# The rows of an expert's list placed over the partitions in another order

## The chip, the cores and the metric

The kernel runs on one core of a Trainium2 chip, as one program with one launch. The metric is the device time in microseconds of one execution, the median of the runs shown. The engines are named as the profile names them: PE multiplies matrices (PEld is its loading of weights, which overlaps), DVE and ACT work on vectors, POOL issues the indirect transfers, SP issues the plain ones. The transfers of both run on the core's 16 DMA engines.

## What is computed

Two decoder layers over 512 positions of width 1024, in float32. Each has a mixer (layer 0: state-space groups beside a convolution module; layer 1: sparse attention), a norm, a mixture of experts, and a norm. The change lies in the mixture of experts, which both layers have:

```
scores = sigmoid(x @ router_w)                       # 512 x 64
idx = top 8 of scores + router_b; gate = normalized scores * 2.5
for each expert e:                                   # 64 experts, width 256
    xb = the rows of x that chose e
    y  = (silu(xb @ w_gate[e]) * (xb @ w_up[e])) @ w_down[e] * gate
routed[token] += y;   out = routed + shared expert
```

512 x 8 = 4096 rows go to 64 experts, 64 to an expert on the mean.

## The kernel before

`moe_layer` runs once per layer. After the router it cuts every expert's rows into lists: a large list has up to 128 rows, a small one up to 64. The lists fill **slots**, and four slots make a **round**: slots 0 and 1 hold a list of up to 128 rows each, slots 2 and 3 a list of up to 64 each. A round has three **steps**: k = 0 and k = 1 run one slot each over all 128 partitions; k = 2 is *paired* and runs slot 2 on partitions 0 to 63 and slot 3 on partitions 64 to 127. One more step stands ahead of the first round. With the reference's inputs each layer has 16 rounds.

Which rows a step takes is worked out on the chip. `posb` holds, for each token and slot, the token's place in that slot's list, from 1. `one_hot` compares it on DVE with a row of the constants (`slotno`, which is partition number + 1) and so makes a matrix with a one where token and partition belong together. `slot_list` multiplies it on PE with `entry`, which gives each partition its token's number, the row to write and the gate; `take_list` turns them into the indices `idx` (and later `rows`). A partition without a row gets an index beyond the bounds, and the transfer skips it.

POOL's queue then brings the rows: `gather` (L337) is an indirect transfer from `h_dram` into `xg[k]`, one row of 1024 floats to a partition, and `send` (L352) an indirect transfer of the results `y[k]` into `y_dram`, where each token has 8 rows of its own. On PE a step is `rows_transposes` (L464), `gate_up` (L482 for one slot, L485 paired), `hidden_transposes` (L495) and `down` (L515, paired L518). The order is written out by hand: in the loop at L633 the gate and up projection of the next step runs ahead of the down projection of this one, so that L482 of a round's first step stands before L518 of the round before.

SP's queue brings the expert weights, 2 MB for gate and up (`load_gu`, L196) and 1 MB for down (`load_dn`, L199) a slot, spread evenly over the partitions. There is one buffer per slot, so a load is issued when PE has read the slot's last weights: `gate_up_free` and `down_free` (L301 to L307) wait for `gu_done` and `dn_done`. SP works in order, so slot 0's gate-and-up load of the next round stands behind the two down loads that wait for L518. `gate_up` waits for the load through `gu_landed`.

After the last round SP loads the written rows of `y_dram` back (L295), and `row_sums` adds them up by token on PE (L526, L534) and DVE. The last two steps are not written out: `where_last_steps_go` makes a matrix from their token numbers, whatever partitions they stand on.

The constants are one table in DRAM, made on the host by `constant_table`. Its first 128 columns are loaded first; the rest (L1256) is the last of the first loads.

Of the kernel before, what the change touches and what calls it, by code (L numbers as in the profile page):

```python
# [17 lines left out]
P = 128  # L18
SEQ, D, NT = 512, 1024, 4
# [4 lines left out]
HP = P // 2  # L24
# [37 lines left out]
class Chain:  # L62
# [5 lines left out]
    def mark(self, instruction):  # L68
        instruction.then_inc(self.sem, 1)
        self.count += 1  # L70
        return self.count
# [19 lines left out]
def moe_layer(nc, g, w, layer, out=None):  # L91

    with Part(nc, f"moe{layer}") as s:
# [5 lines left out]
        c = g.c  # L99
# [17 lines left out]
        hot = s.sb("hot", [P, NT, P], BF16)  # L117
        hot2 = [s.sb(f"hot2_{h}", [P, NT, P], BF16) for h in range(2)]
# [94 lines left out]
        def step_no(t, k):  # L213

            return STEPS * t + k + 1

        def slot(t, k):

            return 0 if type(t) is int and t < 0 else SLOTS * t + k + 1
# [5 lines left out]
        def begun(n):  # L225

            return type(n) is not int or n > 0

        def paired(t, k):

            return k == STEPS - 1 and not (type(t) is int and t < 0)
# [537 lines left out]
        def _(dve):  # L769
# [37 lines left out]
            def one_hot(t, k):  # L807
                b = step_no(t, k)
                if begun(b):
                    dve.wait_ge(list_done, b)  # L810
                if not paired(t, k):
                    dve.tensor_tensor(hot[:], c["slotno"].unsqueeze(1).to_broadcast([P, NT, P]),
                                      posb[:, :, ds(slot(t, k), 1)].to_broadcast([P, NT, P]), ALU.is_equal).then_inc(hot_ready, 1)
                else:
                    for h in range(2):
                        last = dve.tensor_tensor(hot2[h][:, :, HP * h:HP * h + HP], c["slotno"][:, 0:HP].unsqueeze(1).to_broadcast([P, NT, HP]),
                                                 posb[:, :, ds(slot(t, k) + h, 1)].to_broadcast([P, NT, HP]), ALU.is_equal)
                    last.then_inc(hot_ready, 1)

# [57 lines left out]
            for a, b in ((0, NT - 1), (NT - 1, NT)):  # L877
                dve.wait_ge(scores_ready, 1 if a == 0 else 2)
                link(dve.tensor_tensor(biased[:, a:b, :], scores[:, a:b, :], rb[:].unsqueeze(1).to_broadcast([P, b - a, E]), ALU.add))
                for i in range(a, b):  # L880
                    last = mark(dve.max(top[:, i, :], biased[:, i, :]))
                dve.wait_ge(dve_steps.sem, last)
                for i in range(a, b):
                    last = mark(dve.match_replace(rest[:, i, :], top[:, i, :], biased[:, i, :], -3e38))
# [13 lines left out]
            for i in range(NT):  # L898
                last = dve.tensor_scalar(gate[:, i, :], gate[:, i, :], ginv[:, i:i + 1], ROUTE_SCALE, ALU.mult, ALU.mult)
# [42 lines left out]
            dve.tensor_copy(entry[:, :, 0:NBT, 8], gleft).then_inc(tables, 1)  # L942
            dve.wait_ge(tables, TABLES)
            one_hot(-1, 2)
            take_list(-1, 2)
            one_hot(0, 0)
            shared_sum(0)
            take_list(0, 0)
            one_hot(0, 1)
            keep(-1, 2)  # L950
            shared_hidden(2)
# [78 lines left out]
def constant_table():  # L1030

    p, q = np.arange(P), np.arange(NBT)
    half = HD // 2
    inv = np.float32(10000.0) ** (-np.arange(half, dtype=np.float32) / np.float32(half))
    ang = np.arange(SEQ, dtype=np.float32)[None, :] * inv[p % half][:, None]
    ends = np.arange(32) * CSTRIDE + CLEN - 1
    t = np.arange(NT)[None, :, None] * P + p[:, None, None]
    parts = {
        "ident": np.eye(P), "upto": p[:, None] <= p[None, :], "ones": np.ones((P, P)), "negones": -np.ones((P, P)),
        "rowno": np.repeat(p[:, None], P, 1), "slotno": np.repeat(p[None, :] + 1, P, 0),  # L1040
        "thresholds": np.where((p == FIRST)[:, None], np.tile(np.concatenate([[-1.0], np.arange(1, 4) * P]), 2)[None, :],
                               np.concatenate([np.arange(4) * P + HP, np.arange(4) * P])[None, :]),
        "aslot": np.repeat(np.where(q < 2, 1 - q, np.where((q - 1) % SLOTS < 2, 1 + (q - 1) // SLOTS * 2 + (q - 1) % SLOTS, -1e6))[None, :], P, 0),
        "bslot": np.repeat(np.where((q == 0) | ((q - 1) % SLOTS < 2), -1e6, (q - 1) // SLOTS * 2 + (q - 1) % SLOTS - 2)[None, :], P, 0),
        "tokhi": np.arange(NT)[None, :] * P + p[:, None] // 16 * 16, "toklo": np.repeat(p[:, None] % 16, NT, 1),
        "rowhi": (np.arange(NT)[None, :] * P + p[:, None] // 16 * 16) * TOPK, "rowlo": np.repeat(p[:, None] % 16, NT, 1) * TOPK - 1,
        "negtrash": -(SEQ * TOPK + p[:, None]),
        "cos": np.cos(ang), "sin": np.sin(ang) * np.where(p[:, None] % HD < HD // 2, 1.0, -1.0),
        "causal": np.concatenate([np.zeros((P, (NT - 1) * P)), np.where(p[None, :] > p[:, None], 1e30, 0.0)], axis=1),
        "cmpmask": np.where(ends[None, None, :] > t, 1e30, 0.0).reshape(P, -1),  # L1050
        "anycmp": (p[:, None] >= CLEN - 1),
    }
    table = np.concatenate([np.asarray(v, np.float32) for v in parts.values()], axis=1)
    at, where = 0, {}
    for k, v in parts.items():
        where[k] = (at, at + v.shape[1])
        at += v.shape[1]
    return np.ascontiguousarray(table), where
# [1252 lines left out]
```

## Time and profile before

| | us |
|---|---|
| median of 3 runs | 2029.78 |
| lowest and highest run | 2027.98, 2032.41 |
| span of the profiled execution, first to last instruction | 2022.2 |
| PE busy in it | 1949.2 |
| DVE, ACT, POOL busy in it | 748.4, 407.9, 393.0 |

The profile is of one execution. Its span has no launch around it, which is why it lies below the median of the runs. Waits are put down to what came last before an instruction could start. Lines of PE matmuls overlap one another, so the mean time of one (0.6 us) is more than the pace at which they follow (0.44 us). Loads on SP's queue and indirect transfers on POOL's are counted from their issue to their landing.

### The profile page before, as it was taken

The numbers are of one execution on the slowest core, as the hardware profiler recorded it, in microseconds if no ns is written. First come the engines' busy times: TensorE is split into PE (matmuls) and PEld (weight loads), VectorE is DVE, ScalarE is ACT, GpSimd is POOL, SyncE is SP. The second block draws the span as 40 slices with busy tenths as digits, with TensorE's granted clock in tenths as the row PEclk, the third lists the DMA queues.
The fourth block names the chain that finished last, engine by engine and source line by source line (L and its number), as shares of the span: only waits on it lengthen the run. The fifth ranks groups of instructions, "written<-read, shape, count | busy, mean of one in ns | idle before, by whom it ended". The sixth has DMA issues, their size and how long they took to land. (4 is left out here: it accounts for less than half of the span.)

```text
span 2022.2 us, 26516 instructions
## 1 busy us (share of the span) xinstructions
PE 1949.2 (96%) x8550; PEld 974.8 (48%) x8550; DVE 748.4 (37%) x1957; ACT 407.9 (20%) x905; POOL 393.0 (19%) x385
## 2 busy tenths in 40 slices
PE   8998999999999999998999999999999999999997
PEld 4453544444444444444447666554444444444443
DVE  4863442222222222245443775352222222222227
ACT  3113111111111111111002775021111111111111
POOL 0003001111111111100111998200111111111110
PEclk9999999999999999998999999999999999999999
DMA  7266957999999999977500000965999999999977
GB/s 245 60 135 244 364 206 310 398 414 400 414 398 383 398 398 404 403 312 318 116 35 1 1 2 23 418 240 218 389 401 407 411 412 390 401 408 417 380 317 326
DMA packets 118833, 602.57 MB, mean 298 GB/s; under 512 B 38668, under 2 KB 42764, under 8 KB 80496
## 3 DMA queue, kind: packets, MB, share of 16 engines
q1 hardware_dynamic: 91120, 535.72, 67.3%
q0 software_dynamic: 27648, 65.99, 8.3%
q8 instruction: 40, 0.66, 0.1%
q14 instruction: 25, 0.20, 0.0%
HBM read 544.08 MB, written 92.27 MB: 315 GB/s over the span
## 5 line engine op out<-in xcount | busy, mean ns | idle before, releaser
L482 PE MATMUL moe_bank<-moe_weights,moe_xgT 128*128 128x512 f32 x1024 | 462.1, 605 | 16.8 <-DMA moe_weights<-in_ex_weights 16.4
L482 PEld LDWEIGHTS moe_bank<-moe_weights,moe_xgT 128*128 128x128 f32 x1024 | 191.7, 192 | 236.9 <-issue 219.2
L849 DVE TENSOR_TENSOR moe_hid<-moe_sil,moe_bank 128x256 f32<-128x256 f32 x98 | 41.3, 421 | 664.7 <-ACT moe_sil L704 664.7
L352 POOL DMA_INDIRECT y<-moe_xy,moe_rows x94 | 95.0, 1011 | 922.5 <-DVE moe_idx L829 539.4
L515 PE MATMUL moe_bank<-moe_weights,moe_hidT 128*128 128x512 f32 x512 | 230.5, 593 | 0.0
L485 PE MATMUL moe_bank<-moe_weights,moe_xgT 128*64 128x512 f32 x512 | 226.6, 595 | 0.0
L485 PE MATMUL moe_bank<-wide,moe_xgT 128*64 128x512 f32 x512 | 226.6, 595 | 0.0
L704 ACT ACTIVATE moe_sil<-moe_bank 128x256 f32<-128x256 f32 x98 | 37.7, 384 | 663.7 <-PE moe_bank L482 462.4
L857 DVE TENSOR_SCALAR moe_xy<-moe_bank,moe_sgate 128x512 f32<-128x512 f32 x98 | 73.6, 751 | 208.0 <-PE moe_bank L515 138.5
L337 POOL DMA_INDIRECT moe_xy<-h,moe_idx x98 | 100.2, 1022 | 251.6 <-issue 197.3
L515 PEld LDWEIGHTS moe_bank<-moe_weights,moe_hidT 128*128 128x128 f32 x512 | 92.5, 191 | 93.4 <-issue 93.4
L485 PEld LDWEIGHTS moe_bank<-moe_weights,moe_xgT 128*64 128x64 f32 x512 | 67.5, 137 | 128.8 <-issue 127.9
L464 PEld LDWEIGHTS moe_bank<-const_sb,moe_xy 128*128 128x128 f32 x784 | 99.8, 191 | 57.3 <-issue 50.9
L716 ACT ACTIVATE moe_xy<-moe_bank,moe_sgate 128x512 f32<-128x512 f32 x98 | 67.4, 687 | 290.9 <-PE moe_bank L515 190.7
L518 PE MATMUL moe_bank<-moe_weights,moe_hidT 128*64 128x512 f32 x256 | 116.6, 598 | 2.0 <-ACT moe_hidT L708 2.0
L518 PE MATMUL moe_bank<-wide,moe_hidT 128*64 128x512 f32 x256 | 116.7, 598 | 0.0
L391 PE MATMUL moe_bank<-wide,xT 128*128 128x512 f32 x256 | 112.2, 594 | 4.4 <-PEq L48 4.4
L464 PE MATMUL moe_bank<-const_sb,moe_xy 128*128 128x128 f32 x784 | 105.9, 278 | 0.1
L391 PEld LDWEIGHTS moe_bank<-wide,xT 128*128 128x128 f32 x256 | 47.7, 190 | 60.9 <-issue 60.9
L842 DVE COPY moe_xgT<-moe_bank 128x512 f32<-128x512 f32 x98 | 67.8, 692 | 8.1 <-PE moe_bank L464 7.6
L697 ACT ACTIVATE moe_xgT<-moe_bank 128x512 f32<-128x512 f32 x98 | 58.5, 597 | 52.8 <-PE moe_bank L464 52.8
L485 PEld LDWEIGHTS moe_bank<-wide,moe_xgT 128*64 128x64 f32 x512 | 67.5, 137 | 0.0
(406 smaller groups left out, 2474.3 us busy)
## 6 DMA issues: line engine op xcount, KB each, us to landing
moe_weights<-in_ex_weights SPq DMA_DIRECT2D x96, 2048.0 KB, 19.6
moe_weights<-in_ex_weights SPq DMA_DIRECT2D x96, 1024.0 KB, 18.2
wide<-in_ex_weights SPq DMA_DIRECT2D x34, 2048.0 KB, 23.3
wide<-in_ex_weights SPq DMA_DIRECT2D x34, 1024.0 KB, 15.2
y<-moe_xy SPq DMA_DIRECT2D x8, 4096.0 KB, 28.2
moe_weights<-y SPq DMA_DIRECT2D x16, 1024.0 KB, 19.3
wide<-y SPq DMA_DIRECT2D x8, 1024.0 KB, 14.2
odd_win<-in_od_w_in_heads SPq DMA_DIRECT2D x1, 4288.0 KB, 20.4
```

What stands on the lines that cost most here:

```text
L337: pool.indirect_dma_start(out=xg[k], out_offset=None, in_=h_dram[0:SEQ, :], in_offset=IndirectOffsetOnAxis(ap=idx[k][:, 0:1], axis=0), bou ...
L352: pool.indirect_dma_start(out=y_dram[:, :], out_offset=IndirectOffsetOnAxis(ap=rows[k][:, 0:1], axis=0), in_=y[k], in_offset=None, bounds_ ...
L391: mm = pe.matmul(bout[n % 4][:, :], g.xT[:, k, i * P:(i + 1) * P], g.wide[:, k, h * 512:(h + 1) * 512], start=(k == 0), stop=(k == KC - 1))
L464: mm = pe.transpose(bX[n // 4][:, (n % 4) * P:(n % 4 + 1) * P], xg[k].rearrange("t (k c) -> t c k", c=KC)[:, n, :], c["ident"])
L482: mm = pe.matmul(bG[:, :], xgT[:, n, :], wgu[j][:, :, n, :], start=(n == 0), stop=(n == KC - 1))
L485: mm = pe.matmul(bG[HP * h:HP * h + HP, :], xgT[:, n, HP * h:HP * h + HP], wgu[2 + h][:, :, n, :], start=(n == 0), stop=(n == KC - 1))
L515: mm = pe.matmul(bY[half][:, :], hidT[:, n, :], wdn[j][:, n, cols], start=(n == 0), stop=(n == HC - 1))
L518: mm = pe.matmul(bY[half][HP * h:HP * h + HP, :], hidT[:, n, HP * h:HP * h + HP], wdn[2 + h][:, n, cols], start=(n == 0), stop=(n == HC - 1))
L697: act.activation(xgT[:, 0:4, :].rearrange("p k t -> p (k t)"), bX[0][:, :], ACT.Copy).then_inc(xT_a, 1)
L716: act.activation(y[k][:, 0:512], bY[0][:, :], ACT.Copy, scale=sgate[k][:, 0:1]).then_inc(y_a, 1)
L842: dve.tensor_copy(xgT[:, 4:8, :].rearrange("p k t -> p (k t)"), bX[1][:, :]).then_inc(xT_v, 1)
L857: dve.tensor_scalar(y[k][:, 512:1024], bY[1][:, :], sgate[k][:, 0:1], None, ALU.mult).then_inc(y_v, 1)
```

## The change

The table of constants gets two rows more, `fullno` and `halfno`, repeated over the partitions, and `one_hot` compares with these in place of `slotno`. `fullno` gives each of the 128 partitions the place in the list that it takes, for an unpaired step; `halfno` gives the same for the 64 partitions of a half, for a paired step. Written out, the n-th row of a list (n from 0) stood on partition n; now it stands on a partition p with 8*(p>>6) + ((p>>2)&7) = n mod 16, so that rows 0 to 15 stand in sixteen different sets of eight partitions (set 0 is the partitions 0 to 3 and 32 to 35), rows 16 to 31 again, and so on. In a paired step a half has eight such sets, and its n-th row stands in set n mod 8. The same rows are gathered, multiplied and written, each to its own place in `y_dram`. The instructions of every engine are the same in kind, shape, number and order; only the load of the constants (L1256) is wider, 2776 columns in place of 2584.

```diff
@@ one_hot
                 if not paired(t, k):
-                    dve.tensor_tensor(hot[:], c["slotno"].unsqueeze(1).to_broadcast([P, NT, P]),
+                    dve.tensor_tensor(hot[:], c["fullno"].unsqueeze(1).to_broadcast([P, NT, P]),
                                       posb[:, :, ds(slot(t, k), 1)].to_broadcast([P, NT, P]), ALU.is_equal).then_inc(hot_ready, 1)
                 else:
                     for h in range(2):
-                        last = dve.tensor_tensor(hot2[h][:, :, HP * h:HP * h + HP], c["slotno"][:, 0:HP].unsqueeze(1).to_broadcast([P, NT, HP]),
+                        last = dve.tensor_tensor(hot2[h][:, :, HP * h:HP * h + HP], c["halfno"].unsqueeze(1).to_broadcast([P, NT, HP]),
                                                  posb[:, :, ds(slot(t, k) + h, 1)].to_broadcast([P, NT, HP]), ALU.is_equal)
@@ constant_table
     t = np.arange(NT)[None, :, None] * P + p[:, None, None]
+    in_engine = (p & 3) + ((p >> 5) & 1) * 4
     parts = {
...
+        "fullno": np.repeat((16 * in_engine + 8 * (p >> 6) + ((p >> 2) & 7) + 1)[None, :], P, 0),
+        "halfno": np.repeat((8 * in_engine + ((p >> 2) & 7) + 1)[None, :HP], P, 0),
```

## Rows read from the trace of the kernel before

**Rows 1.** The page: busy time, share of the span, instructions of each engine.

```profile
PE 1949.2 (96%) x8550; PEld 974.8 (48%) x8550; DVE 748.4 (37%) x1957; ACT 407.9 (20%) x905; POOL 393.0 (19%) x385
```

**Rows 2.** Who PE waited for: us in total, times, longest.

```profile
PE moe_bank L482 <- DMA moe_weights<-in_ex_weights: 16.4, 13, 2.0
...
PE moe_bank L526 <- DMA wide<-y: 2.5, 2, 1.5
...
PE moe_bank L526 <- DMA moe_weights<-y: 1.0, 2, 0.5
```

**Rows 3.** Stretches: length, busy PE, PEld, DVE, ACT, POOL, PE clock, DMA share, GB/s.

```profile
343.30:520.80 177.50, 177.50 (x715) 82.57 (x712) 44.96 (x141) 29.11 (x61) 30.48 (x30) 1.00 0.99 406
520.80:854.40 333.60, 324.07 (x1283) 150.35 (x1280) 81.52 (x258) 53.20 (x110) 55.00 (x55) 0.99 0.97 399
1425.50:1603.00 177.50, 177.50 (x715) 82.57 (x712) 44.88 (x141) 29.12 (x61) 30.49 (x30) 1.00 0.99 405
1603.00:1898.30 295.30, 288.44 (x1142) 133.79 (x1138) 71.63 (x225) 46.66 (x97) 48.77 (x48) 0.99 0.98 402
...
378.80:414.30 35.50, 35.50 (x148) 16.52 (x144) 9.00 (x29) 5.82 (x13) 6.10 (x6) 1.00 1.00 415
595.50:632.70 37.20, 37.20 (x143) 17.11 (x143) 7.86 (x23) 5.10 (x11) 5.50 (x6) 0.95 0.93 379
```

**Rows 4.** The chain that ended last, layer 1: start us, us, what.

```profile
1603.12 6.97 PE moe_bank L482 x16
...
1618.23 20.70 DMA moe_weights<-in_ex_weights
...
1654.25 22.28 DMA moe_weights<-in_ex_weights
1676.58 8.83 PE moe_bank L482 x16
```

**Rows 5.** The timeline of PE: start us, us, instruction, [idle before <- releaser].

```profile
558.00 6.28 PE L482 MATMUL moe_bank<-moe_weights,moe_xgT 128*128 128x512 f32 x14 [1.57 <-DMA moe_weights<-in_ex_weights]
...
1638.98 7.13 PE L482 MATMUL moe_bank<-moe_weights,moe_xgT 128*128 128x512 f32 x16 [0.36 <-DMA moe_weights<-in_ex_weights]
...
1676.58 8.83 PE L482 MATMUL moe_bank<-moe_weights,moe_xgT 128*128 128x512 f32 x16 [1.94 <-DMA moe_weights<-in_ex_weights]
```

**Rows 6.** DMA issues, 308 to 558 us, then 558 to 854: KB, us to landing.

```profile
moe_weights<-in_ex_weights SPq DMA_DIRECT2D x21, 2048.0 KB, 16.2
...
moe_weights<-in_ex_weights SPq DMA_DIRECT2D x24, 2048.0 KB, 21.2
moe_weights<-in_ex_weights SPq DMA_DIRECT2D x24, 1024.0 KB, 22.6
...
y<-moe_xy,moe_rows POOLq DMA_INDIRECT x24, 10.7
moe_xy<-h,moe_idx POOLq DMA_INDIRECT x24, 14.9
```

**Rows 7.** The page: DMA queue, packets, MB, share of 16 engines.

```profile
q0 software_dynamic: 27648, 65.99, 8.3%
```

**Rows 8.** The page: DMA issues of the whole span.

```profile
moe_xy<-h,moe_idx POOLq DMA_INDIRECT x98, 14.7
y<-moe_xy,moe_rows POOLq DMA_INDIRECT x94, 10.6
const_sb<-in_const_table SPq DMA_DIRECT2D x1, 1292.0 KB, 17.3
```

**Rows 9.** The one-hot tile's instructions: ns lowest, median, highest, first and last start.

```profile
L812 DVE TENSOR_TENSOR moe_hot<-const_sb,moe_posb x68: 679/681/692, 274.3 to 1942.4; 128x512 bf16<-128x512 f32 x68
L816 DVE TENSOR_TENSOR moe_hot<-const_sb,moe_posb x64: 413/417/420, 284.2 to 1931.0; 128x256 bf16<-128x256 f32 x64
```

**Rows 10.** The chain again, at the end of layer 1.

```profile
1958.69 5.70 DMA y<-moe_xy,moe_rows
```

## The prediction

> **What bounds the kernel now.** I read the page's busy table first: PE is busy 96% of 2022.2 us, everything else below 50%, so a gain has to come out of PE's idle time or out of time in which PE runs slowly [rows 1]. The table of who waited for whom gives PE's idle time by cause. The largest entry is L482, the gate and up projection of an unpaired step, waiting 16.4 us for expert weights, 13 times and never over 2.0 us; no wait of PE for a gathered row stands in it [rows 2].
>
> Then I cut the two MoE loops into rounds (a round is three steps: two unpaired, one paired; four experts' weights, 16 rounds a layer). The stretches show two regimes [rows 3]. In each layer the second to the sixth round take 177.5/5 = 35.5 us with PE busy all the time: PE's own pace. From the seventh on rounds are longer: nine in layer 0 take 333.6 us, eight in layer 1 take 295.3 us. Over PE's pace that is 333.6 - 9 x 35.5 = 14.1 us and 295.3 - 8 x 35.5 = 11.3 us, together 25.4 us. It is made of the 16.4 us of waiting and of what follows a wait: four late rounds (one is shown) have PE's clock at 0.95 on the mean, 0.05 x 37.2 = 1.9 us each, 7.4 us in all. The chain shows one of them: an L482 step takes 6.97 us in the ordinary case, and 8.83 us behind the 1.94 us wait of 1676.58; in that round the clock was at its half level (1.2 of 2.4 GHz) for part of the time [rows 4, 5].
>
> What makes the weights late? The chain names it: slot 0's gate-and-up load is issued at 1618.23 or 1654.25 and lands 20.70 and 22.28 us later, just behind the moment PE wants it [rows 4]. Up to 558 us the same kind of load took 16.2 us at the median, afterwards 21.2 us [rows 6]: a backlog grows over some seven rounds until the head start is used up, and from then on each round pays. But in a late round the 16 DMA engines are only 0.93 busy on the mean and move 379 GB/s, while a clean round reaches 1.00 and 415 GB/s [rows 3]. A load lands when the last of its engines is done; so late loads beside a mean of 0.93 mean that some engines are behind and others idle.
>
> **The change part by part.** *Which rows go where.* Skipped rows move nothing: the software queue moved 65.99 MB, or 65.99e6/4096 = 16,111 rows of D x 4 = 4096 bytes [rows 7], not the 192 x 128 that its 98 gathers and 94 scatters [rows 8] could name. A list is shorter than its places, so where its rows stand decides which partitions carry traffic. I evaluated the reference's router on its inputs: lists of 16 to 137 rows, mean 64. Placed one after another from partition 0 (and, in a paired step, from 0 and 64), the partitions 0 to 63 are full and 64 to 127 half empty. The new formula gives the n-th row to the set 8*(p>>6) + ((p>>2)&7) = n mod 16, sixteen sets of eight partitions. Counted by these sets, the fullest one (set 0) gets 376 and 370 rows over the 16 rounds of the two layers before, 23.3 a round, and 272 and 278 after, 17.2 a round; the mean is 15.7 and stays; the emptiest goes from 5.1 and 6.3 to 14.1 and 14.2.
>
> That a set is one engine's share is the change's premise; no row of the trace names engines. The Trainium skill (DMA: Bandwidth & Descriptors, The descriptor swizzle) gives this same formula for a transfer to 128 partitions; the 0.93 beside late loads agrees with uneven engines, but does not show which.
>
> *What a round costs an engine.* Four slots of 2048 + 1024 KB [rows 6] are 12.58 MB, 786 KB for each of 16 engines; each row adds 4.1 KB for the gather and 4.1 KB for the scatter. Set 0 before: 786 + 24 x 8.19 = 983 KB in a full round. If that engine never rests in a late round of 37.2 us, its rate is 983/37.2 = 26.4 GB/s. It fits the onset: 37.2 - 35.5 = 1.7 us a round, over seven rounds 11.9 us of head start, and the first late steps stand at 558.00 and 1638.98 us, seven rounds into each loop [rows 5]. A lower end for the rate is a sixteenth of 415 GB/s, 25.9.
>
> After: 786 + 17.2 x 8.19 = 927 KB, 35.1 us at 26.4 GB/s: under PE's 35.5. At 25.9 it is 35.8 us, 0.3 too long, 16 x 0.3 = 4.8 us in a layer, and the 11.9 us of head start cover that. The worst run of rounds (layer 1, with 21, 21 and 22 rows) costs 36.3, 36.3 and 36.6 us, 2.7 us over PE's pace together, covered as well. I take 26.4, as it comes from late rounds, and hence no L482 wait at all: **25.4 us gone**, bounds 20 (a few waits left at the ends of the loops, one clock drop each) and 25.4. What is late next is PE itself; a load that lands in 16 us, where 20.7 us was just too late, has 4 us to spare.
>
> *The one-hot compares* read other columns of the same constant tile with the same shapes and counts (68 of 681 ns, 64 of 417 ns) [rows 9]; no instruction is added, removed or moved on any engine. Cost nothing; were each a tenth slower, DVE (37% busy [rows 1]) would hide it, and uncovered it would be some 7 us, in 132 places of which PE waits for none now [rows 2].
>
> *The constant table* grows by 192 columns, 98 KB: 0.24 us at 406 GB/s, in a load that takes 17.3 us [rows 8] and whose first reader waits for stores that are issued later. Between 0 and 0.24 us; I take 0.
>
> *Gathers and scatters.* A transfer also waits for its fullest engine: at most 8 rows before, about 5 after. The gathers' 14.9 us and scatters' 10.7 us at the median [rows 6] should shrink by a few us. PE never waits for them, except at the end of a layer, where the last scatter (5.70 us) releases the loads of the stored rows and L526 then waits, 3.5 us over both layers [rows 2, 10]. Three to eight rows on an engine become three; between 0 and 1 us, I take 0.4.
>
> **Sum.** 25.4 + 0.4 = 25.8 us off the profiled 2022.2 us span: 1996.4. The median of the runs, 2029.78, lies 7.6 us above that span, and I leave that as it is: 2029.8 - 25.8 = **2004.0 us**.
>
> **The rivals.** (1) *A roof on all engines together.* The late stretches move 399 and 402 GB/s, the clean ones 406 and 405 [rows 3]; if 400 were what memory gives, a balanced round of 16 x (786 + 15.7 x 8.19) KB = 14.6 MB would take 36.6 us, 1.1 over PE's pace; 16 x 1.1 - 11.9 = 5.7 us late in each layer, 7.6 with one clock drop. 15 of the 25 us would stay: 2019 us. Against it: 415 GB/s in a whole clean round, and less, not more, traffic in the late rounds. Chance 0.07.
>
> (2) *The change doesn't do what it says.* If software transfers give each engine eight neighbouring partitions, the first 64 places of the new order are partitions 0 to 31 and 64 to 95: four neighbours on each side are as full as before, 24 rows a round, and the time stays at 2029.8 us. For it: no row names engines. Against it: nothing in the trace either way. Chance 0.07.
>
> (3) *The emptiest engines become the bound, and it is slower.* Sets 12 to 15 carry few rows now, so a slower engine among them would be hidden. Set 15 rises from 786 + 5.7 x 8.19 = 833 to 786 + 14.2 x 8.19 = 902 KB a round. It decides from 902/37.2 = 24.2 GB/s downwards, 8% under the others; at 24.0 GB/s its 833 KB take 34.7 us today, unseen, and its 902 KB 37.6 us: 16 x 2.1 - 11.9 = 21.7 us late in each layer in place of 12.7, 2048 us. Against it: a clean round with share 1.00 and 415 GB/s leaves little room for an engine 8% slower. Chance 0.04. The Trainium skill (DMA: Bandwidth & Descriptors, Latency and other measured facts) speaks for this rival: it lists engines 7 and 15 as usually slower than the rest. No row here shows single engines.
>
> **How the numbers follow.** The forecast has 0.82, with a range of its own from 2001 to 2008 us (runs of before spread by 4 us, and up to 5 us of waits may stay). Rival 1 has 0.07 and is a gain too; rival 2 has 0.07; rival 3 has 0.04. Faster by over 0.2% (4 us, about what a measurement of this kernel can tell from no change): 0.89; within it 0.07; slower 0.04. Range for 8 in 10: 2000 to 2014 us, the forecast's own with half-way forms of rival 1.
>
> **What would show it.** Right: every round at 35.5 us to the end of both loops, no L482 wait for weights, the clock at 1.00 throughout, slot loads that land in some 16 us in late rounds too, gathers well under 14.9 us. Rival 1: the share near 1.00 and waits left in the last rounds. Rival 2: rows as before. Rival 3: waits that begin before the seventh round, with a share far below 1. The prediction would also be wrong if PE's pace of 35.5 us itself changed.

## The result and the profile after

The changed kernel takes 1998.03 us at the median of 5 runs (1997.1 to 2001.2), the kernel before 2029.78 us (2027.08 to 2032.65, 5 runs). The ratio is 0.9853, 95% interval 0.9837 to 0.9869: 1.5% faster, 31.7 us. The forecast was 25.8 us and 2004.0, with a range that ends at 2000: the sign was right, the gain too small, and the time lies outside the range.

The profiled execution of the changed kernel spans 1999.4 us; its own time is 2001.2, so 1.8 us lie around the span. First PE's waits, as in [rows 2] (us in total, times, longest), without the lines of the mixers:

```profile
PE moe_bank L464 <- DMA moe_xy<-h,moe_idx: 2.2, 2, 1.5
PE moe_bank L518 <- ACT moe_hidT L708: 1.9, 2, 1.0
...
PE moe_bank L482 <- DVE moe_xgT L842: 0.4, 2, 0.2
```

L482 no longer waits for weights at all, and L526's 3.5 us for the stored rows are gone as well. A small wait is new: 2.2 us for gathered rows. The same stretches of the loops as in [rows 3] (length, busy time of PE, PEld, DVE, ACT, POOL, PE's clock, DMA share, GB/s):

```profile
345.70:523.20 177.50, 177.50 (x716) 82.57 (x712) 44.30 (x141) 29.09 (x61) 30.38 (x30) 1.00 1.00 412
523.20:842.80 319.60, 319.60 (x1285) 148.74 (x1281) 79.71 (x253) 52.41 (x109) 54.68 (x54) 1.00 1.00 412
1413.90:1593.00 179.10, 177.60 (x715) 82.60 (x712) 44.43 (x141) 29.12 (x61) 30.39 (x30) 1.00 0.99 404
1593.00:1877.80 284.80, 284.13 (x1141) 132.19 (x1137) 71.06 (x225) 46.55 (x97) 48.60 (x48) 1.00 1.01 416
```

The nine rounds of layer 0 that took 333.6 us take 319.6, which is 9 x 35.5: PE is busy in all of it, at full clock. The eight of layer 1 take 284.8 in place of 295.3; the 0.8 us over 8 x 35.5, and 1.6 us in the stretch before, are the new wait. The loads land sooner (the DMA issues from 558 to 842 us, as in [rows 6]):

```profile
moe_weights<-in_ex_weights SPq DMA_DIRECT2D x24, 2048.0 KB, 11.8
moe_weights<-in_ex_weights SPq DMA_DIRECT2D x24, 1024.0 KB, 11.6
...
y<-moe_xy,moe_rows POOLq DMA_INDIRECT x24, 10.1
moe_xy<-h,moe_idx POOLq DMA_INDIRECT x24, 12.6
```

A slot's gate-and-up load lands in 11.8 us where it took 21.2, and as soon in the late rounds as in the early ones (11.9 up to 558 us). The prediction expected some 16. Gathers went from 14.9 to 12.6 us, scatters only from 10.7 to 10.1. Nothing else of note moved; the constants' load and the one-hot compares cost what they did (page and tile, as in [rows 8, 9]):

```profile
const_sb<-in_const_table SPq DMA_DIRECT2D x1, 1388.0 KB, 17.5
```

```profile
L812 DVE TENSOR_TENSOR moe_hot<-const_sb,moe_posb x68: 679/681/691, 276.8 to 1921.9; 128x512 bf16<-128x512 f32 x68
L816 DVE TENSOR_TENSOR moe_hot<-const_sb,moe_posb x64: 412/416/419, 286.7 to 1910.6; 128x256 bf16<-128x256 f32 x64
```

The two profiled executions differ by only 2022.2 - 1999.4 = 22.8 us, the medians by 31.7. That gap is what the first experiment is about.

### The profile page after: what moved, and what is told of

It is laid out like the page before. It is cut to its first block and busy times, and to the rows that moved or that the text cites. A ratio compares the mean times of both kernels' runs of the same rounds, so it can differ in the third digit from the quotient of the medians.

```text
span 1999.4 us, 26516 instructions
## 1 busy us (share of the span) xinstructions
PE 1945.0 (97%) x8550; PEld 974.1 (49%) x8550; DVE 745.1 (37%) x1957; ACT 407.6 (20%) x905; POOL 392.1 (20%) x385
## 5 line engine op out<-in xcount | busy, mean ns | idle before, releaser
L482 PE MATMUL moe_bank<-moe_weights,moe_xgT 128*128 128x512 f32 x1024 | 455.0, 597 | 0.4 <-DVE moe_xgT L842 0.4
L482 PEld LDWEIGHTS moe_bank<-moe_weights,moe_xgT 128*128 128x128 f32 x1024 | 189.4, 190 | 214.8 <-issue 214.8
L485 PE MATMUL moe_bank<-moe_weights,moe_xgT 128*64 128x512 f32 x512 | 226.6, 595 | 0.0
L485 PE MATMUL moe_bank<-wide,moe_xgT 128*64 128x512 f32 x512 | 226.6, 595 | 0.0
L485 PEld LDWEIGHTS moe_bank<-moe_weights,moe_xgT 128*64 128x64 f32 x512 | 67.5, 137 | 128.9 <-issue 127.9
L842 DVE COPY moe_xgT<-moe_bank 128x512 f32<-128x512 f32 x98 | 67.7, 691 | 10.1 <-PE moe_bank L464 9.6
L485 PEld LDWEIGHTS moe_bank<-wide,moe_xgT 128*64 128x64 f32 x512 | 67.5, 137 | 0.0
## 6 DMA issues: line engine op xcount, KB each, us to landing
moe_weights<-in_ex_weights SPq DMA_DIRECT2D x96, 2048.0 KB, 11.9
moe_weights<-y SPq DMA_DIRECT2D x16, 1024.0 KB, 16.4
```

The lines of the kernel that those rows point to most:

```text
L482: mm = pe.matmul(bG[:, :], xgT[:, n, :], wgu[j][:, :, n, :], start=(n == 0), stop=(n == KC - 1))
L485: mm = pe.matmul(bG[HP * h:HP * h + HP, :], xgT[:, n, HP * h:HP * h + HP], wgu[2 + h][:, :, n, :], start=(n == 0), stop=(n == KC - 1))
L842: dve.tensor_copy(xgT[:, 4:8, :].rearrange("p k t -> p (k t)"), bX[1][:, :]).then_inc(xT_v, 1)
```

## The experiments

Theory A is that of the prediction: in the loops only the load of the fullest engine over a round counts, against PE's 35.5 us and a head start of 11.9 us.

**The kernel before once more** (`e1_before_again`, no edit).

> The kernel before, unchanged, profiled a second time. The predicted gain of 25.4 us was read from one execution with a span of 2022.2 us; the measured one is 31.7 us at the median. Theory A (that execution was a quick one of its kind, and the 7.6 us between its span and the median were mostly lateness, not launch): a kernel's time lies some 1.8 us over its span in every run, spans lie between 2025 and 2031 us, and this profile shows more than 25.4 us of rounds over PE's 35.5 us pace, 27 to 34. Rival B (the extra gain lies outside the two loops): the rounds again add up to 25 us over the pace, and the rest of the span differs from that of the changed kernel by some 6 us.

Measured: 2029.78 us (12 runs), ratio 1.0007 (0.9994 to 1.002), profiled span 2031.5. Here and in 17 runs of the kernel before beside it, the time is the span + 1.8 us, and times go from 2022.0 to 2034.0. So the execution behind the prediction, 2022.2 + 1.8 = 2024.0, was a quick one; that half of theory A holds. The other half does not. The stretches of this profile, early and late rounds of each layer:

```profile
344.90:522.40 177.50, 177.50 (x716) 82.57 (x713) 44.68 (x141) 29.14 (x61) 30.39 (x30) 1.00 0.99 407
522.40:856.20 333.80, 321.04 (x1285) 149.37 (x1281) 81.11 (x258) 53.24 (x110) 54.96 (x55) 1.00 0.97 399
1432.90:1646.90 214.00, 213.10 (x859) 99.13 (x855) 53.84 (x169) 34.99 (x73) 36.46 (x36) 1.00 0.98 404
1646.90:1907.20 260.30, 251.18 (x1001) 116.77 (x997) 63.04 (x197) 40.85 (x85) 42.52 (x42) 0.99 0.98 400
```

333.8 - 9 x 35.5 = 14.3 and 260.3 - 7 x 35.5 = 11.8: 26.1 us of lateness, not 27 to 34; near the 25.4 of [rows 3]. It is made up differently, of 21.9 us of waits (there 16.4) and one drop of the clock in place of four. So the loop term does not depend much on the execution, and rival B is nearer: the rest lies outside the loops. Part of it is the mixer of layer 1, where PE's clock differs. The stretch from the end of layer 0 to the start of layer 1's out projection, in this execution:

```profile
941.00:1265.00 324.00, 309.90 (x2043) 190.63 (x2043) 166.69 (x528) 123.96 (x378) 155.10 (x146) 0.96 0.14 41
```

and in the changed kernel's:

```profile
928.00:1246.00 318.00, 305.97 (x2043) 189.10 (x2043) 165.16 (x527) 123.36 (x375) 155.08 (x146) 0.97 0.15 41
```

The change touches nothing there, and in the execution of [rows 1] the kernel before had 0.97 too.

**Only the unpaired steps** (`e2_full_only`).

```diff
-c["halfno"].unsqueeze(1)
+c["slotno"][:, 0:HP].unsqueeze(1)
```

> Only the unpaired steps have the new order, the paired ones keep the old. Theory A (what counts is how much the fullest engine has to carry over a round, against 11.9 us of head start): the fullest set carries 18.5 rows a round in place of 17.2, 938 KB, 35.5 us at 26.4 GB/s; the backlog never passes 5 us, so no wait for weights, and the time is that of the whole change, ratio 0.985 to 0.987. Rival C (each transfer counts for itself, by its own fullest engine): two thirds of the gain, ratio 0.990, and waits left.

Measured: 1999.9 us, ratio 0.9858 (0.9831 to 0.9886); no wait for weights, late rounds of layer 0:

```profile
521.80:841.40 319.60, 319.60 (x1285) 148.75 (x1282) 79.92 (x253) 52.41 (x109) 54.74 (x54) 1.00 1.00 412
```

The whole gain, with a third of the transfers as uneven as before. The interval just excludes rival C's 0.990.

**Only the paired steps** (`e3_half_only`).

```diff
-c["fullno"].unsqueeze(1)
+c["slotno"].unsqueeze(1)
```

> Only the paired steps have the new order. Theory A: the fullest set carries 22.0 rows a round in place of 23.3; the backlog reaches 11.9 us at the tenth or eleventh round in place of the seventh, and 11 us of lateness remain of 25, a few more with drops of the clock: ratio 0.992 to 0.994. Rival C (each transfer counts for itself): a third of the gain, ratio 0.995. In the profile, theory A wants clean rounds of 35.5 us up to the tenth.

Measured: 2010.42 us, ratio 0.9908 (0.9887 to 0.9929). No round is late by weights before the eighth of layer 0 and the ninth of layer 1 (the seventh in both layers before); from there on:

```profile
558.40:849.10 290.70, 285.34 (x1141) 132.75 (x1137) 72.61 (x229) 47.35 (x98) 48.60 (x48) 1.00 0.98 403
...
1675.00:1928.80 253.80, 249.60 (x1003) 116.10 (x999) 63.72 (x199) 41.39 (x86) 42.52 (x42) 1.00 0.99 405
```

290.7 - 8 x 35.5 = 6.7 and 253.8 - 7 x 35.5 = 5.3: 12.0 us of lateness where 11 were expected. The onset is one or two rounds earlier than the tenth, and a late round loses less, 0.8 us in place of the 1.1 that 22.0 rows give at 26.4 GB/s: the two misses cancel in the total. Less load on the fullest engine moves the onset and takes half of the lateness, as a backlog does. The time is a little better than expected (0.992 to 0.994): at the median 19.0 us are gained, of which the loops show 25.4 - 12.0 = 13.4. The profiled execution took 2019.2 us, the other five 2009.3 to 2012.9 at a higher granted clock (0.990 to 0.993, against 0.988), so the rest most likely lies with the clock and not with the rows.

**Half a turn for every second list** (`e6_half_turn`).

```diff
-"fullno": np.repeat((16 * in_engine + 8 * (p >> 6) + ((p >> 2) & 7) + 1)[None, :], P, 0),
+"fullno": np.repeat(((p + HP) % P + 1)[None, :], P, 0),
...
-c["fullno"].unsqueeze(1)
+c["fullno" if k == 1 else "slotno"].unsqueeze(1)
...
-c["halfno"].unsqueeze(1)
+c["slotno"][:, 0:HP].unsqueeze(1)
```

> The old order everywhere, but the second unpaired step of a round (k = 1) begins its list at partition 64 in place of 0. Every single transfer is then as uneven as before (7.9 rows on its fullest set at the mean, 6.0 with the whole change), but over a round the two lists fill each other's gaps: 19.6 rows on the fullest set in place of 23.3, 947 KB, 35.9 us at 26.4 GB/s. Theory A: the backlog stays below 10 us of the 11.9, so no wait or one or two at the end of layer 1; ratio 0.985 to 0.988, gathers still take over 14 us. Rival C (each transfer counts for itself): no gain, ratio 0.998 to 1.000.

Measured: 1998.24 us, ratio 0.9848 (0.9825 to 0.9872): all of the gain, though each transfer is as uneven as before. Its late rounds and its loads from 556 to 840 us:

```profile
520.50:840.10 319.60, 319.60 (x1285) 148.76 (x1281) 80.23 (x253) 52.50 (x109) 54.68 (x54) 1.00 1.00 412
...
1587.50:1871.60 284.10, 284.10 (x1143) 132.25 (x1139) 71.50 (x225) 46.68 (x97) 48.60 (x48) 1.00 1.00 415
```

```profile
moe_weights<-in_ex_weights SPq DMA_DIRECT2D x24, 2048.0 KB, 15.3
...
moe_xy<-h,moe_idx POOLq DMA_INDIRECT x24, 13.7
```

The load takes 15.3 us, between the 11.8 of the whole change and the 21.2 of before, and PE does not notice. Rival C has fallen: what counts is whether a round is balanced; the single transfer does not decide whether PE waits. (Gathers took 13.7 us, not over 14.)

**Eights of neighbours** (`e4_eights`).

```diff
-"fullno": np.repeat((16 * in_engine + 8 * (p >> 6) + ((p >> 2) & 7) + 1)[None, :], P, 0),
-"halfno": np.repeat((8 * in_engine + ((p >> 2) & 7) + 1)[None, :HP], P, 0),
+"fullno": np.repeat((16 * (p & 7) + (p >> 3) + 1)[None, :], P, 0),
+"halfno": np.repeat((8 * (p & 7) + (p >> 3) + 1)[None, :HP], P, 0),
```

> The n-th row of a list goes to the eights of neighbouring partitions in turn: partitions 8j to 8j+7 are one share, j = n mod 16 (n mod 8 in a half). It tells apart which partitions share an engine. Theory A (the sets of the change's formula, 0 to 3 with 32 to 35 and so on): a list of 64 rows then fills eight whole sets, every other one, and leaves eight empty; the fullest set carries 23.4 and 23.2 rows a round, as before the change; ratio 0.998 to 1.002, waits for weights from the eighth round. Rival 2 of the prediction (an engine has eight neighbouring partitions): this is the order that spreads the rows, no wait, ratio 0.985.

Measured: 2030.19 us, ratio 0.9993 (0.9981 to 1.0005). PE's wait:

```profile
PE moe_bank L482 <- DMA moe_weights<-in_ex_weights: 23.0, 17, 2.0
```

Its late rounds begin with the sixth in layer 0, one before the kernel before, and with the seventh in layer 1; they lose 369.3 - 10 x 35.5 = 14.3 and 332.9 - 9 x 35.5 = 13.4 us. An even spread over eights of neighbours gains nothing: they are not an engine's share. The sets of four and four, 32 apart, fit every run here. The Trainium skill (DMA: Bandwidth & Descriptors, The descriptor swizzle) gives the formula of these sets for a transfer to 128 partitions; the indirect transfers of this kernel agree with it, by the ratios 0.9853 for the change and 0.9993 for these eights.

**The old order reversed** (`e5_reversed`).

```diff
+"fullno": np.repeat((P - p)[None, :], P, 0),
+"halfno": np.repeat((HP - p)[None, :HP], P, 0),
```

> The old order turned round: the n-th row stands on partition 127 - n (in a half on 63 - n), so that set 15, the emptiest before, is now the fullest, with 23.0 and 22.6 rows a round. Theory A with equal engines: 971 to 975 KB a round, 36.9 us at 26.4 GB/s, waits from the eighth or ninth round on, some 20 of the 25 us of lateness, ratio 0.996 to 1.000. Rival 3 of the prediction (an engine among the last ones is slower): at 5% slower 38.7 us a round, 16 x 3.2 - 11.9 = 39 us late in each layer in place of 12.7, ratio 1.02 or more, and waits that begin at the fourth or fifth round.

Measured: 2022.97 us, ratio 0.9954 (0.9938 to 0.9971). The late rounds:

```profile
520.60:852.00 331.40, 322.60 (x1285) 150.00 (x1281) 81.93 (x258) 53.22 (x110) 55.16 (x55) 0.99 0.98 400
...
1603.00:1897.90 294.90, 286.90 (x1144) 133.31 (x1140) 72.05 (x225) 46.68 (x97) 48.59 (x48) 0.99 0.98 402
```

331.4 - 9 x 35.5 = 11.9 and 294.9 - 8 x 35.5 = 10.9: 22.8 us, and the first late round where the kernel before has it. The ratio is a shade under what was expected, a gain of 8.5 us where the loops show 2.6; the mean granted clock of these runs was 0.990, of the kernel before beside them 0.987. With set 15 as the fullest, the kernel is no slower than with set 0: a set 15 that was 5% slower would by the estimate above have cost over 50 us more. The Trainium skill (DMA: Bandwidth & Descriptors, Latency and other measured facts) has engines 7 and 15 as usually slower; for 15, the engine of set 15 by the formula, that does not show in these loops.

**The changed kernel once more** (`e7_after_again`, no edit).

> The changed kernel once more, beside the others, with a second profile. In the first one a round of layer 1 lost 1.5 us and another 0.7 us to a wait for gathered rows, and two more drops of the clock fell outside the loops than in the profile of before. Theory: both vary between executions and the loops and layer ends do not: the loops again run at 35.5 us, a layer's end is again 9.0 us from the last gate-and-up matmul to the first sum and 38.3 and 37.4 us of sums, against 10.1 to 10.9 and 39.1 and 38.2 before; ratio 0.984 to 0.987. Rival: the two waits for gathered rows come back at the same rounds, a lasting cost of the new order.

Measured: 1998.49 us, ratio 0.9834 (0.9817 to 0.985), again a shade under what was expected. The loops and the ends of the layers run as in the first profile, and the wait for gathered rows is there again:

```profile
PE moe_bank L464 <- DMA moe_xy<-h,moe_idx: 1.2, 1, 1.2
```

It falls again into layer 1's second round; the one of 0.7 us does not come back. The second run of the kernel before has 0.9 us of the same wait, `e2_full_only` 1.2 and `e6_half_turn` 1.0, each in the second round of a loop, so it seems to belong to the start of the loop more than to the new order. The rival is half right: it comes back at the same round, but the old order has it too in some executions.

None of the versions that reach the whole gain (this, `e2_full_only`, `e6_half_turn`) is shown to be quicker than the others: their intervals overlap.

## Where the prediction was right and where it was wrong

**What bounds the kernel, and why the weights were late: right, but one reading behind it was not.** The share of 0.93 and the 379 GB/s of "a late round" come from one of the four rounds in which the clock dropped; PE was busy in all of its 37.2 us [rows 3]. Late rounds without a drop had shares of 0.96 to 1.00 and moved 394 to 413 GB/s, as the seventh of layer 0, which holds a wait for weights:

```profile
520.80:558.00 37.20, 35.63 (x148) 16.55 (x145) 9.93 (x34) 6.55 (x14) 6.41 (x7) 1.00 1.00 412
```

So that share could not tell uneven engines from even ones; the runs that move rows could. The lateness of both loops, 25.4 us by the prediction, is gone but for the wait for gathered rows. Between the profiles the loops (first to last gate-and-up step) shrank by 14.2 us in layer 0 and, because of that wait, by 9.1 us in layer 1; against the second profile of after, the second of before lost 14.2 and 11.4.

**Which rows share an engine: right, as far as tested.** It was a premise; `e4_eights` decides it against eights of neighbours. Other pairings of the fours were not run.

**The backlog at 26.4 GB/s with a head start of 11.9 us: right, and near in its totals.** It gave 11 us of lateness for `e3_half_only` (12.0 measured), none for `e2_full_only` and `e6_half_turn`, and some 20 for `e5_reversed` (22.8). In `e3_half_only` the total is in part luck, as the onset and the loss of a round were both off.

**The rivals.** A roof near 400 GB/s: no, the late rounds now move 412 to 416 GB/s and PE waits for no weights. Sets that don't match the engines: no. A slow engine among the last: not with set 15 as the fullest.

**The one-hot compares and the constant table: right**, at nothing.

**Gathers and scatters: here the prediction failed.** It gave the end of a layer "between 0 and 1 us, I take 0.4", from the rows that the last scatter puts on its fullest engine. Measured from the last paired gate-and-up matmul (L485) to the first sum (L526), and over the sums, in layer 1 (lines' first and last start), before:

```profile
L485 PE MATMUL moe_bank<-wide,moe_xgT x16: 592/592/643, 1957.1 to 1963.6; 128*64 128x512 f32 x16
...
L526 PE MATMUL moe_bank<-moe_weights,const_sb x36: 592/592/697, 1976.7 to 2012.4; 128*128 128x512 f32 x36
L526 PE MATMUL moe_bank<-wide,const_sb x20: 592/592/697, 1974.2 to 1993.5; 128*128 128x512 f32 x20
```

and after:

```profile
L485 PE MATMUL moe_bank<-wide,moe_xgT x16: 592/592/643, 1936.7 to 1943.1; 128*64 128x512 f32 x16
...
L526 PE MATMUL moe_bank<-moe_weights,const_sb x36: 592/592/593, 1954.0 to 1989.6; 128*128 128x512 f32 x36
L526 PE MATMUL moe_bank<-wide,const_sb x20: 592/592/697, 1952.2 to 1970.7; 128*128 128x512 f32 x20
```

From the last L485 to the last L526 it was 2012.4 - 1963.6 = 48.8 us and is 1989.6 - 1943.1 = 46.5; in layer 0 the same came down from 49.2 to 47.4. Together 4.1 us, ten times the term; 3.5 of it is L526's wait of [rows 2], which the prediction saw and left standing but for its 0.4. The last scatter shows why. It landed in 5.70 us before [rows 10]; after the change

```profile
L352 POOL DMA_INDIRECT y<-moe_xy,moe_rows x1: 983/983/983, 1938.2 to 1938.2; - x1
...
DMA to landing us min/median/max: 2.4/2.4/2.4
```

and in `e6_half_turn`, where this very scatter has its rows on the same partitions as before:

```profile
L352 POOL DMA_INDIRECT y<-moe_xy,moe_rows x1: 992/992/992, 1932.0 to 1932.0; - x1
...
DMA to landing us min/median/max: 2.7/2.7/2.7
```

In `e3_half_only`, with these partitions too but with late weights, it took 5.6 us. So it was not its own rows. The last weight load, issued some 11 us before that scatter, tells the two cases apart; before:

```profile
L199 SPq DMA_DIRECT2D wide<-in_ex_weights x1: 338/338/338, 1947.3 to 1947.3; - x1
...
DMA to landing us min/median/max: 16.6/16.6/16.6
```

and after:

```profile
L199 SPq DMA_DIRECT2D wide<-in_ex_weights x1: 337/337/337, 1926.8 to 1926.8; - x1
...
DMA to landing us min/median/max: 8.3/8.3/8.3
```

Before, this load landed at 1947.3 + 16.6 = 1963.9 us and the scatter half a microsecond behind it, at 1964.4; after, the load had landed at 1935.1, three microseconds before the scatter began (in `e6_half_turn` at 1931.8, just before the scatter of 1932.0). The backlog of weights held the scatter up, and what removed the backlog freed the end of the layer too. (That the scatter's packets stand among the weights' packets on the fullest engine is argued, not shown.) The mechanism of the prediction was right and was not followed to its last user: the step that failed is the 0.4 us for the end of a layer, worked out from the scatter's own rows. With 4.1 in place of 0.4 the sum is 25.4 + 4.1 = 29.5 us and 2000.3, inside the range, though at its very end: the range had room for a smaller gain and next to none for a larger one.

**What is left** of the 31.7 us, some 2 us and the 1 to 2 us that the new wait costs, most likely lies in PE's clock outside the loops: the mean granted clock of a run was 0.988 in 17 runs of before and 0.990 in 5 of after (span times what the clock lacks of 1: 24.0 and 20.8 us). Some of that is the drops inside the loops, which were counted. That the change causes it is not shown: `e3_half_only`, where weights are still late, lacks the least, 17.4 us over its six runs. Whether the drops in the mixer fall more often with the old order stays open: of the four kernels with late weights in five profiles, three had the long mixer of `e1_before_again` and two had not; of the four profiles without late weights, none had.

**The base.** The prediction left 7.6 us between span and median "as it is". Only some 1.8 us lie between a span and its own time, in every run, so what lies around the span is not why it was below the median; most of the rest was that execution's luck with the clock outside the loops. That harmed nothing, as the difference was taken from the median, but it hid that the profile was of a quick execution.

## What to carry to other kernels

The transfers that skip rows loaded the DMA engines by where their rows stood, and the backlog belonged to the fullest engine summed over a round, not to one transfer: balance the sum (half a turn for one list of a round did it as well as a full spread). Check a share or a rate read from a single round against the rounds beside it. When a backlog goes, follow it to everything that shares the engine, the last transfer of the stage above all. And before a profile's span is set against a median, see how far the runs of that kernel spread.

## What was not expected of the hardware

The mean busy share of the 16 DMA engines was 0.99 to 1.01 in the loops after the change, with PE waiting for no weights; a share above 1 means that busy times of packets overlap, so a share of 1.00 here is no sign of a bound. The landing of layer 1's last scatter (33 rows, counted from the router as the prediction counts) fell from 5.7 to 2.4 us with no change in its bytes.
